# A decoder layer with expert retrieval on one Trainium2 core: token groups in order with carried columns, squares added on VectorE, and the first tabled tile's routes turned before the last scores

## The chip, the core and the metric

The kernel runs on one core of a Trainium2 chip: TensorE (matmuls; PE in the profile, PEld its weight loads), VectorE (DVE), ScalarE (ACT), GpSimd (POOL) and the engine that issues most of the loads (SP), each with its own queue of instructions. They work at the same time and wait for each other on semaphores. The metric is the device time of the whole program in microseconds (us).

## What is computed

One layer over 1024 tokens of width 1024, with 16 meta tokens in front. A mixer (pooling and a short convolution) comes first, then a retrieval: each token picks 8 x 16 of 16384 experts.

```python
def reference(...):
    h = concatenate([meta, x], axis=1)
    xn = rmsnorm(h, norm_mix_g)
    proj = xn @ w_in                       # a | b_gate | c_gate | val, 512 columns each
    ya = rmsnorm(pool_mixer(a, pool_w, pool_scale), norm_a_g)     # windows of 2, 4, 8, 16 tokens
    yb = rmsnorm(b_gate * causal_conv3(c_gate * val), norm_b_g)
    h = (h + concatenate([ya, yb]) @ w_out)[:, 16:]
    xf = rmsnorm(h, norm_ffn_g)
    idx, gates = peer_retrieve(xf, w_query, sub_keys)   # two top-16 of 128 keys, then top-16 of the sums
    h = h + sum_k gates_k * gelu(expert_u[idx_k] . xf) * expert_v[idx_k]
    return rmsnorm(h, norm_final_g)
```

## The kernel before

**Groups.** The mixer works on four groups of 256 tokens, channels on partitions and tokens on columns. `BASE` gives the first column of each group; a group loads 272 columns, its own 256 and the 16 before them, because the pooling windows and the convolution look back. The list `steps` is TensorE's order. For group n it holds six "bcv" steps (two 128-channel pieces of the gates and values each), the sum of squares of the next group's x ("sumsq", a matmul with ones), four "pa" steps (the pooled channels, of the next group), "pool", four "outp" steps with "ynorm" (the sums of squares of y) in the middle, two "turn" steps (transposes), four "query" steps and four "score" steps. A step fills one of four PSUM pairs; ScalarE empties most, VectorE those of outp and ynorm. An fp32 matmul is one instruction in the program and leaves two records in the trace.

**VectorE's filling.** Between its own duties in group n (windows, `conv`, `norm_x`, `conv_gate`, `roots_y`, `add_half`, `norm_h`) VectorE ranks the two tiles of group n - 1. `FILL` says how many us of ranking go to which place ("conv0" to "conv3", "gate", "y", "outp", "query"), and `take` deals out units at the prices in `COST`: four keys units a tile (from L1029 on), candidates, two pairs units, digits, pick, keep. A pick needs 16 ScalarE activations (`pick_places`, L839), which the planner places in ScalarE's queue after a step by `step_at`. What is left is filled with "row" units.

**Tiles.** The eight tiles of 128 tokens go three ways by their rank. Four are gathered: GpSimd fetches one expert row per token and issue (L653) into a ring of eight slots, VectorE takes its dot product (L1153) or adds it up (L1164); these are the row units, 1024 in all. Three are tabled: their gates become a dense table by one-hot matmuls. One is scattered into that table by GpSimd, eight heads of 16 issues (L624). `head_after` says behind which row's issue a head stands in GpSimd's queue; a row's issue waits until the row eight before it is used.

**Table stage.** After the last score, the routes of the three tabled tiles are transposed (`turn_routes`), copied by ScalarE (`turn_out`), and 48 batches of eight tokens follow: VectorE and ScalarE build one-hot columns (L1368, L1372, L952), TensorE multiplies them (L773), ScalarE copies the table out, SP writes it to memory and later reads it back. Every third batch has one row on VectorE; six score tiles of the next stage lie between.

**Dense stage.** 128 tiles of experts: scores of 512 tokens (L760), gelu on ScalarE, the gate from the table on VectorE (L1216), the weighted sum (L806), added up by VectorE (L1222). VectorE's order here is a fixed list, in which the gates and sums stand between the remaining rows and the ranking of the last two tiles; `FIRST_FILL` is the price of what stands before the first gate.

## Time and profile before

| | us |
|---|---|
| median of 3 runs (lowest, highest) | 2604.32 (2603.3, 2606.11) |
| the profiled execution | 2602.52 |
| its span, first to last instruction | 2600.8 |
| TensorE busy | 2507.8 (96%) |
| VectorE busy | 1953.0 (75%) |
| GpSimd busy | 1433.6 (55%) |
| ScalarE busy | 429.7 (17%) |

The times in the rows count from the start of the span. Three stages follow each other: the groups (to 683 us), the tables (to 848) and the dense stage. Read the busy time stage by stage: a share of the whole says little where the stages have different limits. In a timeline row, the bracket gives the idle time before it and what ended it.

### The profile page before, as it was taken

The page shows a single profiled execution, that of the slowest core. Times are in us where ns is not written, and L with a number is a line of the kernel's source. Part 1 is how long each engine was busy: PE and PEld are TensorE (multiplying, and loading weights), DVE is VectorE, ACT ScalarE, POOL GpSimd, SP SyncE. Part 2 cuts the span into 40 slices and gives each one's busy share as a digit, 9 for nine tenths or more (in the row PEclk, how much of TensorE's full clock was granted, in tenths as well). Part 3 has the DMA queues.
Part 4 walks back from the last instruction along what each step waited for, and adds up shares of the span by engine and source line. Part 5 has one row for each costly group of instructions (what it writes and reads, how often), then busy time and mean ns, then how long its engine had stood idle before and what let it go on. Part 6 is the DMA issues. An engine that isn't in the chain of part 4 may idle for free.

```text
span 2600.8 us, 24114 instructions
## 1 busy us (share of the span) xinstructions
PE 2507.8 (96%) x7657; PEld 1378.0 (53%) x7657; DVE 1953.0 (75%) x4210; ACT 429.7 (17%) x789; POOL 1433.6 (55%) x1169
## 2 busy tenths in 40 slices
PE   8999999989888999999999999999999999999998
PEld 7687786866766444444444444444444444444443
DVE  3307778787699688687888777769787786978788
ACT  1211333212688000010010100000000000000001
POOL 0000267778411257666666767667676676767664
PEclk9999999999999999999999999999999999999998
DMA  8453785876678979989999999999999999999997
GB/s 317 183 185 140 269 307 141 263 237 160 196 225 238 337 286 384 402 314 412 374 383 400 374 418 370 389 394 407 417 399 402 377 378 410 402 420 392 409 407 275
DMA packets 288062, 857.88 MB, mean 330 GB/s; under 512 B 42048, under 2 KB 99392, under 8 KB 273344
## 3 DMA queue, kind: packets, MB, share of 16 engines
q0 software_dynamic: 167184, 541.73, 55.5%
q1 hardware_dynamic: 108400, 289.45, 29.5%
q10 hardware_dynamic: 12352, 25.17, 2.6%
q8 instruction: 61, 1.00, 0.1%
q14 instruction: 65, 0.53, 0.1%
HBM read 807.94 MB, written 48.30 MB: 329 GB/s over the span
## 4 chain that ended last, share of the span: by engine, by line
PE 42%; POOL 21%; DMA 20%; issue 8%; DVE 5%; ACT 4%; ACTq 0%; DVEq 0%; SPq 0%; POOLq 0%
POOL ring L653 17%; PE pairs L806 14%; PE pairs L760 12%; DMA ring<-in_expert_v,idx 11%; PE pairs L673 9%; DMA ring<-in_expert_u,idx 7%; POOL gate_tables L624 4%; PE pairs L718 3%; PE pairs L692 1%; ACT arena L952 1%; PE pairs L773 1%; DVE arena L1164 1%; ACT arena L976 1%; ACT pick_all L839 1%; DMA arena<-gate_tables 1%
## 5 line engine op out<-in xcount | busy, mean ns | idle before, releaser
L653 POOL DMA_INDIRECT ring<-in_expert_u,idx x512 | 641.1, 1252 | 654.9 <-DVE dots L1153 382.1
L806 PE MATMUL pairs<-arena 128*128 128x512 f32 x2048 | 887.8, 595 | 18.4 <-DVE arena L1216 14.8
L760 PE MATMUL pairs<-arena 128*128 128x512 f32 x2048 | 882.5, 592 | 0.0
L1153 DVE CUSTOM_DVE_ANT_0 junk<-ring,xf 128x1024 bf16<-128x1024 f32 x512 | 612.6, 1222 | 184.5 <-DMA ring<-in_expert_u,idx 181.5
L653 POOL DMA_INDIRECT ring<-in_expert_v,idx x512 | 575.1, 1123 | 298.3 <-DVE arena L1164 142.9
L806 PEld LDWEIGHTS pairs<-arena 128*128 128x128 f32 x2048 | 390.2, 191 | 513.5 <-issue 508.6
L760 PEld LDWEIGHTS pairs<-arena 128*128 128x128 f32 x2048 | 388.6, 190 | 486.5 <-issue 486.5
L1164 DVE SCALAR_TENSOR_TENSOR arena<-ring,arena 128x1024 f32<-128x1024 f32 x381 | 474.0, 1282 | 105.8 <-DMA ring<-in_expert_v,idx 104.5
L673 PE MATMUL pairs<-arena 128*128 128x256 f32 (+1 forms) x1792 | 402.2, 387 | 5.4 <-ACT arena L909 4.2
L673 PEld LDWEIGHTS pairs<-arena 128*128 128x128 f32 x1792 | 342.0, 191 | 63.4 <-ACT arena L909 4.9
L960 ACT ACTIVATE arena<-pairs 128x512 f32<-128x512 f32 x128 | 76.2, 597 | 1153.4 <-PE pairs L760 1113.9
L624 POOL DMA_INDIRECT gate_tables<-gate,place x128 | 210.7, 1646 | 57.3 <-issue 40.4
L1164 DVE SCALAR_TENSOR_TENSOR xf<-ring,arena,xf 128x1024 f32<-128x1024 f32 x126 | 156.1, 1282 | 31.1 <-DMA ring<-in_expert_v,idx 31.1
L718 PE MATMUL pairs<-arena 128*128 128x512 f32 x256 | 114.7, 606 | 7.4 <-ACT arena L887 7.4
L773 PE MATMUL pairs<-arena 128*128 128x128 f32 x768 | 93.6, 281 | 29.1 <-ACT arena L976 22.9
L1216 DVE TENSOR_TENSOR arena<-arena 128x512 f32<-128x512 f32 x128 | 87.3, 686 | 37.2 <-DMA arena<-gate_tables 20.1
L773 PEld LDWEIGHTS pairs<-arena 128*128 128x128 f32 x768 | 90.4, 196 | 35.2 <-issue 24.5
L1372 DVE TENSOR_SCALAR arena<-iota,arena 128x128 f32<-128x128 f32 x384 | 101.5, 342 | 10.1 <-PE pairs L773 10.0
L1222 DVE TENSOR_TENSOR arena<-arena,pairs 128x512 f32<-128x512 f32 x128 | 87.0, 680 | 17.3 <-PE pairs L806 16.7
L839 ACT ACTIVATE pick_all<-digit,place 128x256 bf16<-128x256 f32 x128 | 80.6, 731 | 39.7 <-DVE digit L1097 39.7
L718 PEld LDWEIGHTS pairs<-arena 128*128 128x128 f32 x256 | 49.6, 194 | 67.9 <-issue 62.4
L632 POOL DMA_DIRECT2D xf<-xf_scratch x4 | 2.5, 626 | 131.5 <-DMA xf_scratch<-arena 131.5
(160 smaller groups left out, 1108.6 us busy)
## 6 DMA issues: line engine op xcount, KB each, us to landing
arena<-in_w_all SPq DMA_DIRECT2D x80, 1024.0 KB, 5.8
arena<-in_uT SPq DMA_DIRECT2D x128, 512.0 KB, 7.3
arena<-in_expert_v SPq DMA_DIRECT2D x128, 512.0 KB, 9.5
arena<-gate_tables SPq DMA_DIRECT2D x32, 1024.0 KB, 9.4
gate_tables<-arena SPq DMA_DIRECT2D x11, 2048.0 KB, 10.4
gate_tables<-junk ACTq DMA_DIRECT2D x4, 2048.0 KB, 12.6
ring<-in_expert_u,idx POOLq DMA_INDIRECT x512, 8.8
ring<-in_expert_v,idx POOLq DMA_INDIRECT x512, 8.9
```

The lines of the kernel that those rows point to most:

```text
L624: nc.gpsimd.indirect_dma_start(out=g_flat, out_offset=bass.IndirectOffsetOnAxis(ap=place[:, k:k + 1], axis=0), in_=gate[:, k:k + 1], in_of ...
L653: nc.gpsimd.indirect_dma_start(out=ring[:, r % RING, :], out_offset=None, in_=expert_u if table == "u" else expert_v, in_offset=bass.Indir ...
L673: last = nc.tensor.matmul(out_, w[:, k, c * P:(c + 1) * P], xn[:, k, :], start=(k == 0), stop=(k == KD - 1))
L718: last = nc.tensor.matmul(pair[:, q * 512:(q + 1) * 512], yT[:, NG * (1 - half) + k, t * P:(t + 1) * P], w_out[q].rearrange("p k n -> p (k ...
L760: last = nc.tensor.matmul(score_bank[x], uslot[:, x % USLOTS, k * P:(k + 1) * P], xfT[:, k, :], start=(k == 0), stop=(k == KD - 1))
L773: last = nc.tensor.matmul(g_bank[(2 * b + m) % 4][:, q * KEYS:(q + 1) * KEYS], hots[:, c, 0, 4 * m + q, :], hots[:, c, 1, 4 * m + q, :], s ...
L806: last = nc.tensor.matmul(o_bank[n % 4], gated[:, x % GSLOTS, t * P:(t + 1) * P], vrows[:, j, half * 512:(half + 1) * 512], start=(j == 0) ...
L839: last = nc.scalar.activation(pick_hot[:, a], digit[:].rearrange("p h s k -> p k (h s)"), ACT.Square, scale=32.0, bias=place16[:, a:a + 1])
L1153: nc.vector.tensor_tensor_reduce(out=junk[:, r % 2, :], in0=row, in1=xf[:, t % 2, :], scale=1.0, scalar=0.0, op0=ALU.mult, op1=ALU.add, ac ...
L1164: nc.vector.scalar_tensor_tensor(out=to[:, k % 2, :], in0=row, scalar=weight[:, k:k + 1], in1=h2 if k == 0 else to[:, k % 2, :], op0=ALU.m ...
L1216: nc.vector.tensor_tensor(s, s, gtab[a // GJ % 2][:, :, a % GJ, :], ALU.mult).then_inc(w_ready, 1)
L1372: last = nc.vector.tensor_scalar(hots[:, c, 1, t, :], iota[:], routeT[:, 1, k:k + 1], routeT[:, 2, k:k + 1], ALU.is_equal, ALU.mult)
```

## The change

Seven edits go together.

- The groups are taken in token order. Groups 1 to 3 load and multiply 256 columns; the 16 older columns are copied from the group before (ScalarE for the pooled channels, VectorE for the convolution's last two).
- VectorE adds up the squares: `add_x` leaves two of eight slices for "sumsq", `add_y` one of four for each half of "ynorm". TensorE's two steps now wait for VectorE.
- "sumsq" stands after the fifth bcv step instead of the fourth, and the squares that feed it one step earlier in ScalarE's queue.
- `FILL` moves ranking between places, and the pick of a "y" stretch now follows "pool" in ScalarE's queue.
- Heads: three behind the first stretch of rows and five behind the second, where it was four and four.
- The first tabled tile's routes are normalised within VectorE's last query stretch (unit "route"), transposed in a new TensorE step between the last query and the first score, and copied by ScalarE there. VectorE's first two one-hot batches no longer wait for the scores.
- `FIRST_FILL` goes from 26 to 42.

```diff
-BASE = (512, 0, 256, 768)
+BASE = (0, 256, 512, 768)
-FILL = [[(f"conv{g}", 4.0) for g in range(4)] + [("gate", 4.0), ("y", 15.0), ("outp", outp), ("query", query)]
-        for outp, query in ((0.0, 0.0), (10.0, 70.0), (10.0, 72.0), (0.0, 62.0))]
+FILL = [[(f"conv{g}", 4.0) for g in range(4)] + [("gate", gate), ("y", y), ("outp", outp), ("query", query)]
+        for gate, y, outp, query in ((0.0, 0.0, 0.0, 0.0), (4.0, 22.0, 10.0, 68.0), (4.0, 22.0, 10.0, 68.0), (0.0, 15.0, 0.0, 66.0))]
-FIRST_FILL = 26.0
+FIRST_FILL = 42.0
...
-        steps += [("bcv", n, i) for i in range(4)]
+        steps += [("bcv", n, i) for i in range(5)]
         steps += [("sumsq", n + 1, 0)] if more else []
-        steps += [("bcv", n, i) for i in range(4, 6)]
+        steps += [("bcv", n, 5)]
...
-        steps += [("query", n, i) for i in range(4)] + [("score", n, i) for i in range(2 * GT)]
+        steps += [("query", n, i) for i in range(4)]
+        steps += [] if more else [("route", n, 0)]
+        steps += [("score", n, i) for i in range(2 * GT)]
...
+        def width(n):
+            return COLS if n == 0 else GW
...
-                    "gate": ("bcv", n, 5), "y": ("ynorm", n, 0) if n < GRPS - 1 else ("turn", n, GT - 1), "outp": ("ynorm", n, 0)}[where]
+                    "gate": ("bcv", n, 5), "y": ("pool", n, 0) if n < GRPS - 1 else ("turn", n, GT - 1), "outp": ("ynorm", n, 0)}[where]
...
+                if n == GRPS - 1:
+                    to_rank.insert([u[0] for u in to_rank].index("digits", 12) + 1, ("route", 0, 0))
...
-                sp.dma_start(xnT[n % 2], hT[:, :, BASE[n]:BASE[n] + COLS]).then_inc(xT_loaded[n], 16)
+                sp.dma_start(xnT[n % 2][:, :, 0:GW], hT[:, :, BASE[n] + META:BASE[n] + COLS]).then_inc(xT_loaded[n], 16)
...
-            head_after = [rows_by[1 + 2 * h // HEADS] + RING - 1 for h in range(HEADS)]
+            head_after = [rows_by[1 if h < 3 else 2] + RING - 1 for h in range(HEADS)]
...
+                    parts = KD if n == 0 else 2
+                    for k in range(parts):
...
+                        elif n > 0 and k == 0:
+                            pe.wait_ge(x_added, n)
+                        last = nc.tensor.matmul(pair[:, 0:width(n)], ones[:], sq[:, k, 0:width(n)], start=(k == 0), stop=(k == parts - 1))
...
-                    pe.wait_ge(squares, n + 1)
+                    pe.wait_ge(y_added, n + 1)
                     for c in range(2):
-                        for k in range(NG):
-                            last = nc.tensor.matmul(pair[:, c * GW:(c + 1) * GW], ones[:], sq[:, c * NG + k, 0:GW],
-                                                    start=(k == 0), stop=(k == NG - 1))
+                        last = nc.tensor.matmul(pair[:, c * GW:(c + 1) * GW], ones[:], sq[:, c * NG, 0:GW], start=True, stop=True)
...
+                elif kind == "route":
+                    pe.wait_ge(d_gates, 1)
+                    for m in range(3):
+                        last = nc.tensor.transpose(pair[:, m * P:(m + 1) * P], route[:, m, 0, :], ident[:])
...
-                if kind == "bcv" and i == 2 and n + 1 < GRPS:
+                if kind == "bcv" and i == 1 and n + 1 < GRPS:
                     square_x(n + 1)
...
+                    if n > 0 and i == 0:
+                        nc.scalar.activation(abuf[n % 2][:, :, 0:META], abuf[(n - 1) % 2][:, :, GW:COLS], ACT.Copy)
...
+                if n + 1 < GRPS:
+                    nc.vector.tensor_copy(c[:, META - 2:META], c[:, COLS - 2:COLS])
+                dve.drain()
+            def add_x(n):
+                dve.wait_ge(x_squared, n + 2)
+                nc.vector.tensor_tensor(sq[:, 0:4, 0:GW], sq[:, 0:4, 0:GW], sq[:, 4:8, 0:GW], ALU.add)
+                dve.drain()
+                nc.vector.tensor_tensor(sq[:, 0:2, 0:GW], sq[:, 0:2, 0:GW], sq[:, 2:4, 0:GW], ALU.add).then_inc(x_added, 1)
...
+            def add_y(n):
+                dve.wait_ge(squares, n + 1)
+                s = sq.rearrange("p (c k) t -> p c k t", c=2)[:, :, :, 0:GW]
+                for c in range(2):
+                    nc.vector.tensor_tensor(s[:, c, 0:2], s[:, c, 0:2], s[:, c, 2:4], ALU.add)
+                dve.drain()
+                nc.vector.tensor_tensor(s[:, :, 0], s[:, :, 0], s[:, :, 1], ALU.add).then_inc(y_added, 1)
...
                     conv(n, g)
+                    if g == 2 and n + 1 < GRPS:
+                        add_x(n + 1)
...
                 fill(n, "y")
+                add_y(n)
                 roots_y(n)
...
-            dve.wait_ge(d_exped, 1)
-            normalise(route[:, 2, 0, :].rearrange("p (h k) -> p h k", h=HEADS), HEADS).then_inc(d_gates, 1)
-            dve.wait_ge(act_emptied, ACT_STEPS)
...
             for b in range(BATCHES):
                 c = b % HOTBUFS
-                if b % (P // HOTS) == 0:
-                    dve.wait_ge(turned_out, b // (P // HOTS) + 1)
+                if b == 0:
+                    act_has("route", GRPS - 1, 0)
+                    dve.wait_ge(pe_step, full(("query", GRPS - 2, 3)))
...
+                elif b == 1:
+                    dve.wait_ge(pe_step, full(("query", GRPS - 1, 3)))
+                elif b == 2:
+                    dve.wait_ge(act_emptied, ACT_STEPS)
```

The planner deals out the units anew. Before, rows 0 to 21 were used in group 1, 22 to 46 in group 2, 47 to 55 in group 3 and 56 to 71 in the table stage; now it is 0 to 26, 27 to 54, 55 to 61 and 62 to 77. In groups 1 and 2 the "y" stretch has a second keys unit of the next tile, and the "outp" stretch has pick, keep and a third keys unit; in group 3 the "gate" stretch is empty.

GpSimd's queue at the two stretches of rows: `ring<-in_expert_u,idx` are the gathered rows, `gate_tables<-gate,place` the scatters. Before:

```order
L632 DMA xf<-xf_scratch 128x1024
L653 DMA ring<-in_expert_u,idx 128x1024 x30
L624 DMA gate_tables<-gate,place 8388608x1 x64
L653 DMA ring<-in_expert_u,idx 128x1024 x25
L624 DMA gate_tables<-gate,place 8388608x1 x64
L653 DMA ring<-in_expert_u,idx 128x1024 x73
```

And now:

```order
L643 DMA xf<-xf_scratch 128x1024
L664 DMA ring<-in_expert_u,idx 128x1024 x35
L635 DMA gate_tables<-gate,place 8388608x1 x48
L664 DMA ring<-in_expert_u,idx 128x1024 x28
L635 DMA gate_tables<-gate,place 8388608x1 x80
L664 DMA ring<-in_expert_u,idx 128x1024 x65
```

One head of 16 scatters moved from the first batch to the second, and the second batch stands behind 63 rows instead of 55.

TensorE's queue in group 1, from the bcv steps to the last output step (`arena,ones` are the two sums of squares). Before:

```order
L673 MATMUL pairs<-arena 128x272 x64
L685 MATMUL pairs<-arena,ones 128x272 x8
L673 MATMUL pairs<-arena 128x272 x32
L692 MATMUL pairs<-arena 128x272 x16
L703 MATMUL pairs<-arena 128x256 x4
L718 MATMUL pairs<-arena 128x512 x16
L708 MATMUL pairs<-arena,ones 128x256 x8
```

And now:

```order
L684 MATMUL pairs<-arena 128x256 x80
L699 MATMUL pairs<-arena,ones 128x256 x2
L684 MATMUL pairs<-arena 128x256 x16
L706 MATMUL pairs<-arena 128x256 x16
L717 MATMUL pairs<-arena 128x256 x4
L731 MATMUL pairs<-arena 128x512 x16
L722 MATMUL pairs<-arena,ones 128x256 x2
```

The sum of squares of x went behind one more bcv step, both sums went from eight matmuls to two, and the columns from 272 to 256.

TensorE's queue at the end of the groups, from the last transposes to the first one-hot products. Before:

```order
L724 MATMUL pairs<-ident,arena 128x128 x16
L673 MATMUL pairs<-arena 128x256 x128
L741 MATMUL pairs<-arena 128x128 x32
L750 MATMUL pairs<-ident,route 128x128 x3
L773 MATMUL pairs<-arena 128x128 x32
```

And now:

```order
L737 MATMUL pairs<-ident,arena 128x128 x16
L684 MATMUL pairs<-arena 128x256 x128
L750 MATMUL pairs<-ident,route 128x128 x3
L758 MATMUL pairs<-arena 128x128 x32
L787 MATMUL pairs<-arena 128x128 x32
```

The three transposes of the routes moved from behind the scores to ahead of them.

## Rows read from the trace of the kernel before

**Rows 1.** Stages: PE, PEld, DVE, ACT, POOL busy us (count), PEclk, DMA share, GB/s

```profile
520.00:683.00 163.00, 149.08 (x617) 114.22 (x615) 121.57 (x522) 44.95 (x71) 123.59 (x83) 0.95 0.64 188
683.00:849.00 166.00, 136.07 (x876) 109.24 (x877) 153.20 (x480) 138.94 (x324) 21.23 (x17) 0.98 0.79 236
...
910.00:2590.00 1680.00, 1667.15 (x3872) 736.65 (x3870) 1346.19 (x1906) 112.46 (x182) 1112.41 (x940) 1.00 0.98 386
```

**Rows 2.** Chain of waits, groups 0 and 1: start, us, engine, line, records

```profile
59.65 3.67 PE pairs L685 x16
63.32 14.67 PE pairs L673 x64
...
263.42 3.47 PE pairs L708 x16
```

**Rows 3.** Timeline of TensorE, group 3: start, us, line, count, idle before

```profile
570.83 3.44 PE L718 MATMUL pairs<-arena 128*128 128x512 f32 x4 [5.09 <-ACT arena L887]
576.55 13.98 PE L718 MATMUL pairs<-arena 128*128 128x512 f32 x28 [2.28 <-ACT arena L887]
...
593.82 13.90 PE L718 MATMUL pairs<-arena 128*128 128x512 f32 x32
...
675.20 7.38 PE L741 MATMUL pairs<-arena 128*128 128x128 f32 x64 [1.21 <-ACT arena L912]
```

**Rows 4.** Timeline of GpSimd around the two scatter batches

```profile
498.83 1.21 POOL L653 DMA_INDIRECT ring<-in_expert_u,idx  x1 [0.30 <-issue]
...
534.80 1.62 POOL L624 DMA_INDIRECT gate_tables<-gate,place  x1 [0.30 <-issue]
...
655.59 1.99 POOL L624 DMA_INDIRECT gate_tables<-gate,place  x1 [0.30 <-issue]
...
667.95 1.00 POOL L653 DMA_INDIRECT ring<-in_expert_u,idx  x1 [0.30 <-issue]
```

**Rows 5.** Timeline of VectorE, group 1, first convolution to root step

```profile
200.98 0.44 DVE L1261 TENSOR_TENSOR arena<-arena 128x272 f32<-128x272 f32 x1 [5.20 <-ACT arena L898]
...
226.52 1.85 DVE L1237 RECIPROCAL arena<-arena 128x272 f32<-128x272 f32 x1 [0.96 <-ACT arena L894]
...
233.98 0.76 DVE L1275 TENSOR_TENSOR arena<-arena 128x256 f32<-128x256 f32 x2 [2.15 <-ACT arena L898]
...
241.32 0.76 DVE L1275 TENSOR_TENSOR arena<-arena 128x256 f32<-128x256 f32 x2 [1.74 <-ACT arena L898]
...
249.71 0.88 DVE L1029 MAX8 tops<-arena 128x8 f32<-128x128 f32 x4
...
266.91 0.29 DVE L1284 CUSTOM_DVE_ANT_0 arena<-pairs,ident 128x128 f32<-128x128 f32 x1 [11.89 <-PE pairs L708]
```

**Rows 6.** Costliest groups: an add or product over 512 columns on VectorE

```profile
L1216 DVE TENSOR_TENSOR arena<-arena 128x512 f32<-128x512 f32 x128 | 87.3, 686 | 37.2 <-DMA arena<-gate_tables 20.1
```

**Rows 7.** Timeline of VectorE from tile 3's keep to the first dense gate

```profile
500.63 0.28 DVE L1139 TENSOR_TENSOR shift<-best 128x128 f32<-128x128 f32 x1
...
672.30 1.23 DVE L1153 CUSTOM_DVE_ANT_0 junk<-ring,xf 128x1024 bf16<-128x1024 f32 x1 [8.07 <-DMA ring<-in_expert_u,idx]
...
685.11 1.23 DVE L1368 TENSOR_TENSOR arena<-iota,arena 128x1024 f32<-128x1024 f32 x1 [10.73 <-ACT arena L942]
...
703.16 1.21 DVE L1153 CUSTOM_DVE_ANT_0 junk<-ring,xf 128x1024 bf16<-128x1024 f32 x1
...
872.67 2.50 DVE L1216 TENSOR_TENSOR arena<-arena 128x512 f32<-128x512 f32 x4 [13.72 <-DMA arena<-gate_tables]
```

**Rows 8.** Timeline of TensorE at the start of the dense stage

```profile
847.81 27.63 PE L760 MATMUL pairs<-arena 128*128 128x512 f32 x64
...
882.37 24.27 PE L806 MATMUL pairs<-arena 128*128 128x512 f32 x56 [2.53 <-DVE arena L1216]
909.51 5.85 PE L806 MATMUL pairs<-arena 128*128 128x512 f32 x13 [2.87 <-DVE arena L1222]
```

**Rows 9.** Waits of TensorE from 1500 us on: total us, times, longest

```profile
PE pairs L806 <- DVE arena L1216: 12.3, 4, 3.9
```

More of the change, by code:

```diff
@@ L324, in program @@
         ACT_STEPS = evictor.count("act")
-        COST = {"keys": 6.8, "cands": 1.4, "pairs": 6.2, "digits": 3.7, "pick": 5.4, "keep": 1.2, "spread": 1.5, "row": 1.35}
+        COST = {"keys": 6.8, "cands": 1.4, "pairs": 6.2, "digits": 3.7, "pick": 5.4, "keep": 1.2, "spread": 1.5, "route": 1.0, "row": 1.35}
         PLACES_US = 10.0
@@ L680, in _ @@
                 if kind == "sumsq":
-                    for k in range(KD):
-                        if k % NG == 0:
-                            pe.wait_ge(x_squared, n + 2 if n or k else 1)
-                        last = nc.tensor.matmul(pair[:, 0:COLS], ones[:], sq[:, k, :], start=(k == 0), stop=(k == KD - 1))
+                    parts = KD if n == 0 else 2
+                    for k in range(parts):
+                        if n == 0 and k % NG == 0:
+                            pe.wait_ge(x_squared, 2 if k else 1)
+                        elif n > 0 and k == 0:
+                            pe.wait_ge(x_added, n)
+                        last = nc.tensor.matmul(pair[:, 0:width(n)], ones[:], sq[:, k, 0:width(n)], start=(k == 0), stop=(k == parts - 1))
                 elif kind == "pa":
@@ L691, in _ @@
                             pe.wait_ge(xn_ready, KD * n + k + 1)
-                        last = nc.tensor.matmul(pair[:, 0:COLS], w[:, k, i % 2 * P:(i % 2 + 1) * P], xnT[n % 2][:, k, :],
+                        last = nc.tensor.matmul(pair[:, 0:width(n)], w[:, k, i % 2 * P:(i % 2 + 1) * P], xnT[n % 2][:, k, 0:width(n)],
                                                 start=(k == 0), stop=(k == KD - 1))
@@ L696, in _ @@
                     for c in range(2):
-                        last = chunk(pair[:, c * 512:c * 512 + COLS], w, c, xnT[n % 2])
+                        last = chunk(pair[:, c * 512:c * 512 + width(n)], w, c, xnT[n % 2][:, :, 0:width(n)])
                 elif kind == "pool":
@@ L918, in _ @@
                         act.dma_start(xfT_d[:, :, c:c + P], xnT[n % 2][:, :, t * P:(t + 1) * P]).then_inc(xfT_kept[n], 16)
+                elif kind == "route":
+                    nc.scalar.activation(routeT[:, :, 0:P], pair[:, 0:3 * P].rearrange("p (m k) -> p m k", m=3), ACT.Copy).then_inc(act_emptied, 1)
                 elif kind == "score":
@@ L1191, in unit @@
                     normalise(gate[:].rearrange("p (h k) -> p h k", h=HEADS), HEADS).then_inc(s_gates, 1)
+                elif kind == "route":
+                    dve.wait_ge(d_exped, 1)
+                    normalise(route[:, 2, 0, :].rearrange("p (h k) -> p h k", h=HEADS), HEADS).then_inc(d_gates, 1)
                 elif kind == "gates":
@@ L1260, in conv @@
                 c, v = projb[:, 2 * g, :], projb[:, 2 * g + 1, :]
-                nc.vector.tensor_tensor(c, c, v, ALU.mult)
+                new = slice(COLS - width(n), COLS)
+                nc.vector.tensor_tensor(c[:, new], c[:, new], v[:, new], ALU.mult)
                 dve.drain()
```

42 lines of the change are left out of this document (22 added, 20 removed).

## The prediction, before the changed kernel ran

> **What bounds the kernel now.** I read the table of stages first. The dense stage (910 to 2590 us) has TensorE busy 1667 of 1680 us, and the group stage before it still has 149 of 163 us in its last group; the table stage between them (683 to 849) has only 136 of 166, with VectorE at 153 [rows 1]. So TensorE is the bound in the first and the last stage and VectorE in the middle one. The dense stage starts when the tables are out, with the same matmuls behind it whenever that is. What ends the table stage earlier moves the end of the program, as long as the gathered rows are as far along by then. So I place the end of the table stage first, then ask what the dense stage does with it.
>
> **Matmuls taken away.** A record over 272 columns takes 14.67 / 64 = 0.229 us, one over 256 columns 3.47 / 16 = 0.217 [rows 2]. In each of groups 1 to 3, the first projection and the six pair steps are 256 records, so the narrower columns save 256 x 0.012 = 3.2 us a group. The sum of squares for x goes from 16 records (3.67 us) to 4 (0.87): 2.8 us, three times. The sum of squares for y does the same, 3.47 to 0.87: 2.6 us, four times. That is 3 x 6.0 + 4 x 2.6 = 28.4 us of TensorE time, and it all lies on the path, since TensorE's rows there follow each other without a hole.
>
> **The hole in the last group.** The first two output steps of group 3 could begin when the pooling step ends (570.83 - 5.09 = 565.7) and are over at 590.5: 24.9 us, where the next two take 13.9 [rows 3]. The 11 us are two waits of 5.09 and 2.28 us for ScalarE's scaled copies, which wait for VectorE's gates, and the clock that they cost: the granted share in that stretch is 0.95 against 1.00 later [rows 1, 3]. VectorE is late there because GpSimd's first scatter batch (64 issues) kept row 30 from being issued before 498.83 [rows 4]. With 48 issues that batch is one head shorter, 33.3 us by the second batch, and VectorE has no ranking left between the two pairs of gates of this group. I take the hole as closed, but for 0.7 us at the root step: 10.4 us gained.
>
> **The new wait at the root step.** Today the root step of y waits for ScalarE alone. Now it also waits for VectorE's add_y, which stands behind the longer "y" stretch. For group 1 I count VectorE from its first convolution (200.98) to TensorE's root step (263.42) [rows 2, 5]. Of these 62.4 us TensorE gives back 5 x 0.43 (pair steps, 32 records each) + 2.8 + 0.4 = 5.3, so add_y must be over 57.1 us after that point. VectorE's own chain there ends at 266.91 - 11.89 = 255.02, which is 54.0 us, of which 0.96 + 2.15 + 1.74 are waits: 49.2 us of work [rows 5]. New are one ranking unit (249.71 to 255.02: 5.3), add_x (an add over 1024 and one over 512 columns; 512 columns take 0.69 [rows 6], so about 2.0) and add_y (three adds over 512, about 2.1), with 0.2 for the carried columns; and 1.7 us that norm_x still waits for its root. Together 60.5, so TensorE waits 3.4 us. For group 2 I take the same; the bounds for the two together are 0 and 13, since VectorE enters group 2 some 2 to 3 us later by the end of group 1's rows. Queued behind this wait are the other two output steps and the projection. Beside it I count back 0.9 us a group that TensorE now waits at the transposes, since VectorE's ranking pick, which held the last output adds, finds its ScalarE part done. Sum at the end of the scores: 28.4 + 10.4 - 6.8 + 1.8 = 33.8, so 682.6 [rows 3] becomes 648.8.
>
> **The turned routes.** VectorE stands idle 10.73 us before the first one-hot batch at 685.11 [rows 7]: 2.5 us after the scores, it still waits for a transpose and a copy. With the routes turned ahead of the scores, two of the batches are built while TensorE does the scores, and the third can start 1.2 us after them. By VectorE that is worth 6 us, by ScalarE's half of a batch, which still starts behind the last score copy, 4. I book it at nothing, because of the next step.
>
> **The second scatter batch.** Five heads now stand behind the issue of row 62, which needs row 54 used. Before, the last 25 rows ahead of that batch were issued from 498.83 to 534.80, when VectorE had used row 46, and 64 scatters took 133.2 us to 667.95, or 33.3 us a head [rows 4]. Row 54 is used now, by my count, at about 497: VectorE reaches the end of tile 3's ranking some 32 us sooner than its present 501 [rows 7] (13 by the two groups ahead, 9 by a punctual start, 6 by a unit that went into the output stretch, the rest by the earlier pick), near 469. Of the twenty rows behind it eight are ready; the other twelve are issues at 1.44 us (25 in 36 us before), the first four at the slow 2.29, and 4.7 us from the last issue to its use: some 27 us. Then 1.6 us to issue row 62, 5 x 33.3 = 166.5 us of scatters, and 0.3 + 4.35 us to the use of row 63, as long as the first row behind the batch needed before (667.95 to 672.30): 670 [rows 4, 7]. VectorE wants row 63 at its sixth batch. Six batches took 685.11 to 703.16 [rows 7]; four of them, 12 us, from 650 on make 662. So the table stage waits 8 us for GpSimd, and the route's gain with it is used up. From the row of the sixth batch to the end of the stage it was 847.8 - 703.2 = 144.6 us [rows 7, 8]; 670 + 144.6 = 814.6, which is 33.2 us sooner. The scatters cost nothing today, since the row that waits for them is wanted only at the very end of the groups.
>
> A scatter takes 1.62 us and 0.30 to the next, but 1.99 beside VectorE's dot products [rows 4]. The Trainium skill (SBUF — State Buffer, "SBUF: two separate sides") says that GpSimd and VectorE share one pair of ports by an exclusive lock, taken by VectorE's two-port modes and by its operations with two inputs in SBUF. Read so, the change adds such operations beside the scatters; the trace shows the slow pitch beside the dot products alone.
>
> **The dense stage.** The table arrives 13.72 us after VectorE ran out of work [rows 7], and TensorE then waits 2.53 us for the second table and 2.87 us for the first sum, which stands behind VectorE's ranking [rows 8]. FIRST_FILL at 42 puts two more ranking units and four more rows into that idle time (some 16 us, just what it holds), and the first sum then comes sooner: 2.9 us. Later TensorE waits 12.3 us in four places for a gate that VectorE did not reach because it waited for rows [rows 9]; with 78 rows used at the end of the tables instead of 72, and ten instead of six before the first gate, each eight tiles carry about 1% fewer rows, and part of this goes. Against it, these rows travel while the tables do. Bounds: 18 us gained (all of these waits and some clock), 8 lost; I take 8 gained, nearer to the few waits that are sure to shrink.
>
> **Sum.** The profiled execution took 2602.5 us, 1.7 more than its span and 1.8 under the median: 2602.5 - 33.2 - 8 = 2561.
>
> **Rivals.** (A) VectorE bounds the groups: add_y is late by 8 us rather than 3.4 in groups 1 and 2, TensorE's clock falls in these holes as it did at 0.95, and VectorE's later end carries over to row 54. For it: VectorE is left with no slack in either group. Price 14 us: 2575. (B) Row 63 is not late, since the rows of group 2 come faster; then the route gives its 4 us, the tables end at 810, and the dense waits go in full: 2547. (C) The dense stage takes gain back: transfers fill it at a share of 0.98 and 386 GB/s [rows 1], and ten rows of 0.52 MB pulled forward are 13.5 us of them, in the way of the tables that TensorE waits for. Without the 8, and with 8 lost: 2577. (D) All 80 scatters run at the slow pitch of 2.29 us, 17 us more: 2578. That is what the rule on the shared ports would make of it. (E) The slower one: GpSimd's second batch decides. If row 54 is used as late as row 46 is now plus eight rows, at 541, five heads end at 709, row 63 comes at 714, and the tables end at 858, ten later than today, though every group was shorter; with nothing gained behind it, 2613. It decides from about 530 on. Against it: VectorE's rows of group 2 no longer wait for a scatter.
>
> **Chances.** Forecast 0.58, A 0.13, B 0.10, C 0.09, D 0.05, E 0.05. A, B, C and D are all faster; E alone is slower. The range from 2543 to 2588 takes in A to D and the bounds of the dense stage, and leaves out E and worse cases of A. A run of this kernel can be told from another at about 0.2%, 5 us: faster 0.93, same 0.02, slower 0.05.
>
> **What would show it.** In the changed profile: 256-column records throughout groups 1 to 3; a wait of a few us for the new adds before the root steps of groups 1 and 2, none before the first output steps of group 3; the scores over near 649; a VectorE wait of some 8 us for a gathered row in the sixth one-hot batch, just behind the 80th scatter; the last table matmul near 815; and fewer than four waits for gates in the dense stage. If the scores end at 649 but the tables after 830, the scatter step was wrong; if the tables end near 815 and the program does not end near 2560, the dense step was.

## The result: half of the forecast gain, and the profile after

The changed kernel takes 2580.5 us (2574.7 to 2585.4, four runs) beside 2603.8 of the kernel before; the ratio is 0.9918, 95% interval 0.990 to 0.9936. The forecast was 2561: the direction was right, 23 us came instead of 42. The profiled execution took 2585.4 us, with a span of 2583.3 (before 2602.5 and 2600.8).

The table of stages of the changed kernel (busy us of TensorE, weight loads, VectorE, ScalarE, GpSimd with their counts, TensorE's granted clock, DMA share, GB/s), to be held against [rows 1]:

```profile
520.00:683.00 163.00, 150.69 (x700) 120.23 (x699) 128.21 (x556) 62.00 (x116) 129.21 (x81) 0.98 0.58 155
683.00:849.00 166.00, 135.61 (x799) 102.43 (x798) 147.80 (x483) 120.86 (x280) 34.93 (x31) 0.97 0.84 253
910.00:2590.00 1680.00, 1657.20 (x3855) 732.71 (x3853) 1327.21 (x1824) 116.31 (x189) 1092.42 (x928) 0.99 0.97 383
```

TensorE's timeline (start, us, line, what, count, idle time before and what ended it) gives the places where time was to be won. L758 are the scores that close each group:

```profile
183.01 7.38 PE L758 MATMUL pairs<-arena 128*128 128x128 f32 x64 [1.21 <-ACT arena L931]
...
241.16 13.90 PE L731 MATMUL pairs<-arena 128*128 128x512 f32 x32
258.73 2.04 PE L722 MATMUL pairs<-arena,ones 128*128 128x256 f32 x4 [3.67 <-DVE arena L1318]
260.56 15.82 PE L731 MATMUL pairs<-arena 128*128 128x512 f32 x32
...
343.17 7.38 PE L758 MATMUL pairs<-arena 128*128 128x128 f32 x64 [1.21 <-ACT arena L931]
...
509.67 7.38 PE L758 MATMUL pairs<-arena 128*128 128x128 f32 x64 [1.21 <-ACT arena L931]
...
656.58 7.38 PE L758 MATMUL pairs<-arena 128*128 128x128 f32 x64 [0.88 <-ACT arena L931]
...
696.55 7.89 PE L787 MATMUL pairs<-arena 128*128 128x128 f32 x48 [8.21 <-DVE arena L1423]
...
831.00 3.73 PE L787 MATMUL pairs<-arena 128*128 128x128 f32 x32
834.57 27.63 PE L774 MATMUL pairs<-arena 128*128 128x512 f32 x64
...
874.71 33.18 PE L820 MATMUL pairs<-arena 128*128 128x512 f32 x72 [8.10 <-DVE arena L1239]
908.98 20.87 PE L820 MATMUL pairs<-arena 128*128 128x512 f32 x48 [1.09 <-DVE arena L1245]
```

From score row to score row, group 3 takes 146.9 us (656.58 - 509.67), 162.6 before: the hole of [rows 3] is closed. Groups 1 and 2 take 160.2 and 166.5, beside 163.3 and 163.7 before: almost nothing won, with the new wait at the root step (L722) in each. In group 2 TensorE also waits 2.55 us for weights at 360.0, which the kernel before does not:

```profile
PE pairs L684 <- DMA arena<-in_w_all: 2.5, 1, 2.5
```

Behind that wait its granted clock is 0.72 from 358 to 364 us. A second run of the same kernel (t8 below) waits 1.77 us there, stays at 1.00 and takes 162.1 us for group 2, so some 4 us of this group belong to the profiled run alone.

The scores end at 664.0 (before 682.6), and the dense scores start at 834.57, 13.2 us before those of [rows 8]. The table stage, cut by the turned routes, is nevertheless 5.4 us longer than before; its hole is the 8.21 us at 696.55.

VectorE's timeline shows what that hole waits for (484.20 is the end of tile 3's ranking, 518.18 the use of row 54, 691.85 that of row 63, in the sixth one-hot batch):

```profile
484.20 0.29 DVE L1157 SCALAR_TENSOR_TENSOR idx<-half_i 128x128 uint32<-128x128 f32 x1
...
518.18 1.23 DVE L1173 CUSTOM_DVE_ANT_0 junk<-ring,xf 128x1024 bf16<-128x1024 f32 x1
...
674.36 4.25 DVE L1423 TENSOR_SCALAR arena<-iota,arena 128x128 f32<-128x128 f32 x16
691.85 1.23 DVE L1173 CUSTOM_DVE_ANT_0 junk<-ring,xf 128x1024 bf16<-128x1024 f32 x1 [13.25 <-DMA ring<-in_expert_u,idx]
...
873.87 2.50 DVE L1239 TENSOR_TENSOR arena<-arena 128x512 f32<-128x512 f32 x4 [9.83 <-DMA arena<-gate_tables]
```

and GpSimd's timeline why the row is late: it stands behind the last of 80 scatters (L635), which began when row 62 was issued. The issue at 505.03 is that of row 54.

```profile
505.03 1.25 POOL L664 DMA_INDIRECT ring<-in_expert_u,idx  x1 [0.30 <-issue]
...
521.91 1.62 POOL L635 DMA_INDIRECT gate_tables<-gate,place  x1 [0.30 <-issue]
...
683.61 1.56 POOL L635 DMA_INDIRECT gate_tables<-gate,place  x1 [0.30 <-issue]
685.48 1.00 POOL L664 DMA_INDIRECT ring<-in_expert_u,idx  x1 [0.30 <-issue]
```

So the wait that was forecast at 8 us is 13.3, and it ends at 691.9, not at 670. From the dense scores on, the changed kernel gains 4.3 us (8 forecast): the second gate table is waited for 8.10 us instead of 2.53, a sum near 1126 for 4.3, and the four waits of [rows 9] are gone.

### The profile page after: what moved, and what is told of

Same layout as the page of the kernel before. It is cut to its first block, busy times and chain, and to the rows that moved or that the text cites. A ratio compares the mean times of both kernels' runs of the same rounds, so it can differ in the third digit from the quotient of the medians.

```text
span 2583.3 us, 23989 instructions
## 1 busy us (share of the span) xinstructions
PE 2485.5 (96%) x7573; PEld 1367.0 (53%) x7573; DVE 1967.7 (76%) x4240; ACT 430.4 (17%) x793; POOL 1438.9 (56%) x1169
## 4 chain that ended last, share of the span: by engine, by line
PE 70%; POOL 8%; DMA 8%; DVE 5%; issue 4%; ACT 3%; DVEq 1%; ACTq 0%; SPq 0%
PE pairs L820 27%; PE pairs L774 27%; PE pairs L684 9%; DMA ring<-in_expert_u,idx 6%; POOL gate_tables L635 5%; POOL ring L664 4%; PE pairs L731 2%; PE pairs L706 2%; ACT arena L972 1%; PE pairs L787 1%; DVE junk L1173 1%; ACT pick_all L853 1%; DMA arena<-gate_tables 1%; DMA arena<-in_w_all 1%; ACT arena L996 1%
## 5 line engine op out<-in xcount | busy, mean ns | idle before, releaser
L820 PE MATMUL pairs<-arena 128*128 128x512 f32 x2048 | 887.3, 595 | 14.7 <-DVE arena L1239 8.5
L635 POOL DMA_INDIRECT gate_tables<-gate,place x128 | 210.3, 1643 | 51.1 <-issue 38.7
L1239 DVE TENSOR_TENSOR arena<-arena 128x512 f32<-128x512 f32 x128 | 87.4, 686 | 25.2 <-DMA arena<-gate_tables 14.7
L1245 DVE TENSOR_TENSOR arena<-arena,pairs 128x512 f32<-128x512 f32 x128 | 86.9, 679 | 13.3 <-PE pairs L820 12.2
```

Of the source, the lines that this page charges most:

```text
L635: nc.gpsimd.indirect_dma_start(out=g_flat, out_offset=bass.IndirectOffsetOnAxis(ap=place[:, k:k + 1], axis=0), in_=gate[:, k:k + 1], in_of ...
L820: last = nc.tensor.matmul(o_bank[n % 4], gated[:, x % GSLOTS, t * P:(t + 1) * P], vrows[:, j, half * 512:(half + 1) * 512], start=(j == 0) ...
L1239: nc.vector.tensor_tensor(s, s, gtab[a // GJ % 2][:, :, a % GJ, :], ALU.mult).then_inc(w_ready, 1)
```

## The experiments

Each ratio is to runs of the kernel before on the same chip. From the traces: the end of the scores, the start of the first dense score behind the tables, and the use of row 63 with VectorE's wait for it (a dash: it did not wait; in the kernel before the row behind the second batch is row 55, and that wait of 8 us ends ahead of the scores' end, [rows 7]).

| kernel | scores end | dense scores start | row 63 | ratio (95%) |
|---|---|---|---|---|
| before | 682.6 | 847.8 | - | 1 |
| changed | 664.0 | 834.6 | 691.9, 13.3 | 0.9918 (0.990-0.9936) |
| t8, changed again | 659.8 | 830.2 | 687.5, 13.0 | 0.9921 (0.9892-0.9949) |
| t1, heads 4 + 4 | 670.4 | 830.4 | - | 0.9922 (0.9894-0.995) |
| t2, routes turned late | 657.5 | 837.5 | 682.3, 12.4 | 0.9931 (0.9911-0.9949) |
| t3, before + early turn | 688.1 | 848.1 | - | 0.9986 (0.9971-1.0001) |
| t4, FIRST_FILL 26 | 659.4 | 829.7 | 687.1, 13.1 | 0.9906 (0.9883-0.9928) |
| t5, heads 3 + 4 + 1 | 655.0 | 815.0 | - | 0.9873 (0.9849-0.9898) |
| t6, unit behind the root | 662.5 | 832.1 | 689.4, 12.3 | 0.9938 (0.9915-0.996) |
| t7, t4 + t5 + t6 | 659.2 | 819.5 | - | 0.9864 (0.9839-0.9888) |
| t9, t5 without the adds | 664.3 | 824.2 | - | 0.989 (0.987-0.991) |
| t10, t5, unit behind the transposes | 668.1 | 828.1 | - | 0.9921 (0.9905-0.9937) |
| t11, t4 + t5 | 657.8 | 817.9 | - | 0.9851 (0.983-0.9872) |
| t12, before, heads 3 + 4 + 1 | 678.7 | 844.7 | - | 0.9966 (0.9955-0.9978) |

Two sums hold through this table. Where the routes are turned early and row 63 is in time (t1, t3, t5, t7, t9, t10, t11), the dense scores start 160.0 to 160.3 us behind the scores' end. Where VectorE waits for row 63 in its sixth batch (changed, t4, t6, t8), they start 142.6 to 142.7 us behind that row's use, whatever the scores did. With the routes turned late the stage is 165.2 (before) and 166.0 (t12), so the early turn is worth 5 us, if the row is there.

**t8, the changed kernel again.**

> The changed kernel once more, beside the three that follow, to have them on one chip. The first run's start lost 3 us at half clock in the first projection (end at 23.0 instead of 19.3), which three of four kernels since have shown too. Expected: scores over between 657 and 664, row 63 used 6 to 7 us behind the 80th scatter, last table matmul 142 to 144 us behind that row's use, time 2577 to 2583.

2579.2 us (2577.0 to 2591.9), as expected. Its start, and that of the first run, ran at half clock where the kernel before's profile did not; the stages 15 to 24 us of the kernel before, of the changed one and of t5, a line each in that order:

```profile
15.00:24.00 9.00, 8.59 (x38) 7.16 (x39) 4.80 (x15) 0.79 (x2) 0.00 (x0) 1.00 0.88 365
```

```profile
15.00:24.00 9.00, 7.80 (x22) 6.07 (x23) 4.59 (x13) 0.40 (x1) 0.00 (x0) 0.62 0.87 352
```

```profile
15.00:24.00 9.00, 8.72 (x38) 7.30 (x39) 4.80 (x15) 0.80 (x2) 0.00 (x0) 1.00 0.91 366
```

It is 22 matmul records (24 in t8) instead of 38 in the stretch, 3 to 4 us lost, in some runs of either kernel (0.64 in t3, 1.00 in t6): chance of the run, not the change. A share between is a stretch of which part ran at 1.2 GHz and part at 2.4.

**t1, the split of the heads undone.**

```
- rows_by[1 if h < 3 else 2]
+ rows_by[1 if h < 4 else 2]
```

> The changed kernel with GpSimd's scatters split four and four heads again. Theory S (the second scatter batch ends the table stage): in the changed kernel row 54 is used at 519, five heads end at 685 and row 63 is used at 691.9, after VectorE waited 13.3 us; the last table matmul is 142.7 us behind that. With four heads the first batch ends 33 us later, near 482, where row 35 is wanted at 485, so rows 35 to 54 slip by some 3 to 6 us; the second batch runs from about 526 to 658 and row 63 is there before VectorE asks (676). No wait in the sixth one-hot batch, last table matmul near 820 instead of 834.5, time 2565 to 2570. Rival H (the longer first batch opens the hole before the output steps of the last group again, as in the kernel before): waits of 5 and 2 us there, scores over near 674 instead of 664, time 2575 to 2590.

The wait for row 63 is gone, as theory S had it, and rival H came with it, larger than it was put: the last group's first output steps wait 12.4 us for ScalarE, which waits for VectorE's gates.

```profile
565.25 15.54 PE L731 MATMUL pairs<-arena 128*128 128x512 f32 x32 [12.44 <-ACT arena L901]
```

The two cancel: 2583.3 us, the changed kernel's time, and not theory S's 2565 to 2570. The new split moved the loss from the last group to the table stage.

**t5, a third batch.**

```
- rows_by[1 if h < 3 else 2]
+ rows_by[1 if h < 3 else 2 if h < 7 else 3]
```

> The changed kernel with the scatters in three batches: three heads where they are, four behind row 62's issue, the eighth behind row 69's. Theory S (row 63, which stands behind the second batch, sets the end of the table stage, whatever the scores do): the second batch ends near 650, row 63 waits for nobody, and the stage is as long as with the four/four split, 160 us from the last score. Scores' end unchanged (657 to 664), last table matmul 10 us sooner (818 to 824), time 2567 to 2573. The eighth head runs some 35 us beside the one-hot batches, and the eight rows in the ring cover it. Rival (VectorE and ScalarE set the length of the stage, and the wait for the row is idle time that they would have somewhere else): last table matmul within 3 us of the changed kernel's, time unchanged.

Now neither is late. VectorE uses row 63 at 669.56 without a wait, and TensorE goes through the stage without the 8 us hole:

```profile
647.60 7.38 PE L758 MATMUL pairs<-arena 128*128 128x128 f32 x64 [0.88 <-ACT arena L931]
...
815.00 27.63 PE L774 MATMUL pairs<-arena 128*128 128x512 f32 x64
...
854.82 33.74 PE L820 MATMUL pairs<-arena 128*128 128x512 f32 x72 [7.78 <-DVE arena L1239]
```

2568.8 us beside the 2579.2 of t8 on the same chip; the intervals overlap by 0.0006, but the slowest of t5's six runs (2571.2) is faster than the fastest of t8's (2577.0). By the sums above, the row's lateness cost the changed kernel 834.6 - (664.0 + 160.0) = 10.6 us, in t8 10.4. Theory S stands, its rival falls.

**t12, the split alone on the kernel before.**

> The kernel before with nothing but the scatters in three batches, three heads, four and one. If the first batch is what made VectorE late in the last group, the hole before its first output steps (waits of 5 and 2 us, 11 us with the clock) closes: scores over near 671 instead of 682.6, last table matmul near 836, time 2590 to 2595, so nearly half of the changed kernel's gain is the split's alone. If VectorE is late there for its ranking units, as its plan of before has more of them between the pairs of gates, the hole stays and the time is within 4 us of the kernel before.

```profile
574.04 13.98 PE L718 MATMUL pairs<-arena 128*128 128x512 f32 x28 [2.64 <-ACT arena L887]
```

Of the hole in [rows 3], 5.09 and 2.28 us, one wait of 2.64 is left; 2594.4 us, 0.34% faster, as expected. The scores end at 678.7 and not near 671, since this run lost some 4 us at its start (granted clock 0.62 there). So some 9 us of the changed kernel's 23 are to be had by this line alone.

**t2 and t3, the turned routes taken out, and put in alone.** In t2 the step "route" of the diff is undone, in t3 it is the only edit on the kernel before.

> The changed kernel with the first tabled tile's routes turned after the scores, as in the kernel before. Theory S: row 63 comes at 692 either way. VectorE would start its batches some 2.5 us behind the last score and reach the sixth 18 us later, near 685, still ahead of the row; the wait shrinks from 13 to about 6 us and the time stays within 3 us of the changed kernel's 2580. Rival (the turned routes are worth their 4 to 6 us there): last table matmul near 839, time 2584 to 2587.

> The kernel before with nothing but the first tabled tile's routes turned ahead of the scores. There row 63 is used at 672.3, before the last score, so no scatter is in the way. Theory S: the route's 4 to 6 us come through, last table matmul near 842 to 844 instead of 847.8, time 2598 to 2600 beside 2604. Rival (ScalarE's half of the batches, which starts behind the last score copy, bounds the stage and the turn is worth nothing anywhere): last table matmul 847 or later, time within 2 us of the kernel before.

t2 is inconclusive in time (2585.0 us, in the rival's range, but 0.9931 against 0.9921 with the intervals overlapping), and its reading was spoilt by the edit itself: without the unit for the route the plan uses one row more in the last group, so that row 63 falls on the third batch and not on the sixth; VectorE asked at 670, and waited 12.4 us again. The row that the kernel before uses at 672.3 is row 55, not row 63 as the expectation of t3 has it; row 63 is in time there all the same. In t3 the stage shrinks from 165.2 to 160.0 us, the 5 us that were expected. But the scores end 5.5 us later than in the profile of before, 3 of them from a half-clock start, the rest from a larger hole in the last group, and the time, 2600.2 us, is 0.14% below before, with an interval that reaches no change. Whether the route's unit makes that hole larger stays open.

**t4 and t11, FIRST_FILL at 26, without and with the third batch.**

> The changed kernel with FIRST_FILL at 26 instead of 42. In the changed kernel the first sums start 13.2 us sooner than before, but TensorE then waits 8.1 us for the second gate table (2.5 before) and 4.3 us at 1126 for a sum; in return the four later gate waits of 12.3 us are gone. Theory D (the rows and ranking units pulled ahead of the first sums cause both): the wait for the second table is back under 4 us and the one at 1126 gone, but gate waits of 6 to 12 us come back later in the dense stage; time within 4 us of the changed kernel. Rival (the late second table has nothing to do with it, and the later waits come back): 2585 to 2592.

> The kernel with the scatters of three, four and one heads and FIRST_FILL at 26, the ranking unit where the changed kernel has it. Tables done at 815 to 820 as without FIRST_FILL's change. If the units and rows pulled forward are what holds up the second gate table, TensorE's wait for it is 3 instead of 8 us and the one near 1110 is gone, against three gate waits of 5 to 6 us in all later on: time 2562 to 2568. If the two cancel, 2567 to 2571.

The wait for the second gate table falls from 8.1 to 3.14 us in t4 and from 7.8 to 3.22 in t11, and the one near 1126 is gone. The rows of the transfers (queue, kind: packets, MB, share of 16 engines) in the 40 us behind the last table matmul, first of the changed kernel, then of t4:

```profile
q1 hardware_dynamic: 5868, 9.48, 65.2%
q0 software_dynamic: 1440, 5.24, 32.7%
```

```profile
q1 hardware_dynamic: 6489, 11.74, 79.5%
q0 software_dynamic: 864, 3.15, 19.7%
```

Both moved nearly the same in all, 14.7 and 14.9 MB; with 5.24 MB of gathered rows (q0) instead of 3.15 the other transfers (q1), the tables among them, got 9.48 MB instead of 11.74. The store of the last table does not tell the two apart (17.0 us to landing, 15.6 in t4, but 17.8 in t11). TensorE goes on with the second table 40.1 us behind the first dense score (874.71 - 834.57), in t4 35.2 (864.89 - 829.72), before 34.6 [rows 8].

```profile
864.89 25.74 PE L820 MATMUL pairs<-arena 128*128 128x512 f32 x56 [3.14 <-DVE arena L1239]
```

That is rival C's mechanism. In return the later gate waits come back, 5.4 us in three in t4 (6 to 12 expected) and more than the 5 to 6 expected in t11; TensorE's waits from 915 us on, t11:

```profile
PE pairs L820 <- DVE arena L1239: 11.4, 4, 3.4
```

In sum FIRST_FILL at 26 is better by 0.12 and 0.22% in the two pairs, each within the intervals: the sign is not settled. t11 has the lowest median of all, 2565.9 us, 1.5% below before; t7 (2566.7) cannot be told from it.

**t6 and t10, the wait at the root step moved away.** The first edit is t6's, on the changed kernel, the second t10's, on t5.

```
- (4.0, 22.0, 10.0, 68.0), (4.0, 22.0, 10.0, 68.0)
+ (4.0, 16.0, 16.0, 68.0), (4.0, 16.0, 16.0, 68.0)
...
- (4.0, 22.0, 10.0, 68.0), (4.0, 22.0, 10.0, 68.0)
+ (4.0, 16.0, 10.0, 75.0), (4.0, 16.0, 10.0, 75.0)
```

> The changed kernel with one ranking unit (6.8 us of VectorE) moved from ahead of the adds for y to behind the root step, in groups 1 and 2 alone. The waits of 3.8 and 4.6 us at the root step, with the clock at half behind them, cost 6.5 us each; both should go, so the scores end some 10 to 13 us sooner (646 to 652). Theory S: VectorE's own work until row 54 is the same, so row 54 is used at most 4 us sooner, row 63 too, and the last table matmul moves by 0 to 4 us: time within 4 us of the changed kernel. Rival (the scores' end sets the table stage's): last table matmul and time 10 us sooner.

> The kernel with the scatters of three, four and one heads, and in groups 1 and 2 one ranking unit (6.8 us of VectorE) moved from ahead of the root step to behind the transposes, so neither the root step nor the transposes wait for it. Theory V (VectorE is full in these groups): each group's rows and ranking end as late as before, VectorE enters the next group's convolutions late, and the wait comes back at the pooling or output steps; scores over within 4 us of the kernel without this edit (655 to 660), time 2565 to 2571. Rival (the waits are only misplaced work): both go for good, scores 10 to 13 us sooner, time 2556 to 2560.

In t6 the root step no longer waits, and what the wait cost can be read: the root and two output steps take 1.03 and 13.90 us here, 2.04 and 15.82 in the changed kernel.

```profile
251.17 1.03 PE L722 MATMUL pairs<-arena,ones 128*128 128x256 f32 x4
252.03 13.90 PE L731 MATMUL pairs<-arena 128*128 128x512 f32 x32
...
277.88 3.65 PE L737 MATMUL pairs<-ident,arena 128*128 128x128 f32 x16 [5.05 <-DVE arena L1354]
```

But the transposes behind the next projection steps now wait 5.05 us for VectorE, and those of group 2 as much (where TensorE's weights also come 3.62 us late); the scores end at 662.5, not at 646 to 652. That part of the expectation was wrong, the time (2584.4, no faster) as theory S had it. In t10 the unit stands behind the transposes too, and the wait comes in the next group, three times as long:

```profile
391.08 2.05 PE L699 MATMUL pairs<-arena,ones 128*128 128x256 f32 x4 [14.91 <-DVE arena L1305]
```

Neither expectation had that: 2583.4 us, 0.5% slower than t5. VectorE's rows slid behind the end of the group there (it waits 13.8 us for them up to 400 us, 3.1 in t5). In none of the three places tried does the unit fit without a wait.

**t7, t4 + t5 + t6.**

> All three edits together on the changed kernel: scatters of three, four and one heads, the ranking unit behind the root step, FIRST_FILL at 26. Theory S: with row 63 out of the way the scores' end counts, so both gains add: scores over at 646 to 652, last table matmul at 806 to 812, the second gate table waited for 3 rather than 8 us; time 2552 to 2560, which is what the prediction had for the changed kernel. Rival: only the larger of the two counts, last table matmul at 818 or later, 2566 or slower.

2566.7 us, with the scores over at 659.2 and the dense scores at 819.5: the rival's figures, not theory S's. The gain of the third batch is there, that of the moved unit is not, as t6 explains.

**t9, TensorE sums the squares again.** On t5, without add_x and add_y; narrow columns, token order and turned routes stay.

```
- parts = KD if n == 0 else 2
+ parts = KD
- pe.wait_ge(y_added, n + 1)
+ pe.wait_ge(squares, n + 1)
```

> The kernel with the scatters of three, four and one heads, and all squares summed by TensorE again (16 columns blocks for x and y each, 256 wide), so VectorE's adds for x and y are gone and token order, 256 columns and the turned routes stay. Theory V (in groups 1 and 2 VectorE has no slack, so what it was given there came straight out of TensorE's gain): TensorE pays 2.6 us more for each sum, seven of them, 18 us in all; the waits at the root steps of groups 1 and 2 (3.8 and 4.6, with clock 5 to 7 each) go, since VectorE reaches the root 4 us sooner and TensorE 5 later, and of the 1.6 in group 3 too. Scores over 3 to 6 us later than with the adds, time 2570 to 2576 beside 2569. Rival (the adds give TensorE their 18 us as planned): scores 14 to 18 later, 2583 or slower. A third way: VectorE's 4 us in each group bring the rows and the end forward, and it is faster, 2565 or less.

The time is in theory V's range, but the scores end 9.3 us later than in t5, between theory V's 3 to 6 and the rival's 14 to 18. The score rows of t5, then of t9:

```profile
179.17 7.38 PE L758 MATMUL pairs<-arena 128*128 128x128 f32 x64 [1.21 <-ACT arena L931]
...
338.16 7.38 PE L758 MATMUL pairs<-arena 128*128 128x128 f32 x64 [1.21 <-ACT arena L931]
...
500.07 7.38 PE L758 MATMUL pairs<-arena 128*128 128x128 f32 x64 [1.21 <-ACT arena L931]
```

```profile
185.56 7.38 PE L760 MATMUL pairs<-arena 128*128 128x128 f32 x64 [1.21 <-ACT arena L933]
...
344.37 7.38 PE L760 MATMUL pairs<-arena 128*128 128x128 f32 x64 [1.21 <-ACT arena L933]
...
507.92 7.38 PE L760 MATMUL pairs<-arena 128*128 128x128 f32 x64 [1.21 <-ACT arena L933]
```

Group 1 takes 159.0 us with VectorE's adds and 158.8 without, group 2 161.9 and 163.6. In group 1 the 5.2 us of matmuls that the adds take off TensorE come back whole, as 3.68 us of waiting for VectorE and 1.8 us of slower steps behind it. Group 2 says less: t9's own wait for weights is 2.7 us there, t5's 1.7. Group 0, where VectorE has time, keeps the gain (6.4 us here, about 1 of them the start), and group 3 1.5 us of it. The time is 2573.5 us: the adds are worth 4 to 5 us (0.989 against 0.9873, intervals overlapping), not 18.

## Why the prediction was half right

**Right.** The bound it named for the table stage: the sixth batch's row decides, not the scores. The closed hole (10.4 us, with some 5 for six narrower pair steps and one sum; group 3 is 15.7 shorter). The waits at the root step, 3.4 us forecast; TensorE's waits up to 683 us (total, times, longest) have them at 3.7 and 4.4 in groups 1 and 2, and 1.5 in group 3:

```profile
PE pairs L722 <- DVE arena L1318: 9.6, 3, 4.4
```

Right too: the route's worth by itself, 4 to 6 us (5), and that row 63 would swallow it. The pitch of the scatters: 80 take 163.6 us (521.91 to 685.48), 166.5 forecast, and most of them 1.6 us each. Rival D fell with that. A scatter beside one of the new adds does take longer; the one beside add_y in group 3:

```profile
573.25 1.29 DVE L1316 TENSOR_TENSOR arena<-arena 128x512 f32<-128x512 f32 x2
...
574.03 1.94 POOL L635 DMA_INDIRECT gate_tables<-gate,place  x1 [0.30 <-issue]
```

By the rule on the shared ports (the Trainium skill, SBUF — State Buffer, "SBUF: two separate sides") the new two-input adds could have slowed the scatters. The trace agrees, as far as lying beside each other shows it: the one beside add_x in group 2 took 2.47 us. But only one of the 80 meets an add, so there was little to lose. That the slow pitch stood "beside the dot products alone" was read too narrowly: in the kernel before, a scatter took 2.51 us beside the products of a pick (L1103 and L1107, at 629.48).

**The step that failed: "Row 54 is used now, by my count, at about 497."** It is used at 518.2 in the profiled run, at 512.6 and 513.2 in t4 and t8, and at 507.9 in t5, whose queues are the same up to there. Everything behind it was right in size: from row 54 to row 63's use 172.8 us forecast (1.6 + 166.5 + 4.65), 173.7 measured. So row 63 comes 21.9 us later than forecast, the dense scores start at 834.6 instead of 814.6, and that is 20 of the 24 us by which the profiled execution missed. The other 4 are the dense stage, 8 forecast and 4.3 measured. Three pieces make the 21 us, and part of them is this run's own:

- Group 2's first convolution on VectorE starts 17.2 us sooner than before (358.1 against 375.3); 22 was counted. The half-clock start costs 3 to 4 us; in t5, which starts at 1.00, it begins at 353.2, the 22 us that were counted. The step "TensorE waits 3.4 us" had the wait right and the price too low: 3.67 us of waiting, with 1.0 and 1.9 us more on the steps behind it, 6.6 in all (5.4 in t5).
- From there to the end of tile 3's ranking, the count had 10 us off ("6 by a unit that went into the output stretch, the rest by the earlier pick"). In the profiled run it is 1 us longer, in t8 4 us shorter (3.6 in t5). The stretch, of the kernel before, of the changed one and of t8 (VectorE's busy time is the third number behind the length):

```profile
375.30:500.90 125.60, 123.07 (x502) 93.63 (x501) 101.50 (x460) 39.10 (x67) 98.30 (x61) 1.00 0.66 178
```

```profile
358.10:484.80 126.70, 118.37 (x468) 90.55 (x469) 105.20 (x469) 41.01 (x69) 87.42 (x53) 0.96 0.67 204
```

```profile
358.30:479.90 121.60, 115.00 (x468) 88.44 (x469) 105.19 (x470) 40.27 (x69) 85.57 (x53) 0.99 0.71 211
```

VectorE has 3.7 us more to do here in both runs, chiefly the new adds, and waits 3.3 us for the root of x, which it did not before; the count of row 54 names neither, though that of the root step has both (1.7 us for this root). The pick's wait shrank by 5 us (8 in t8) and that for the root step by 4 (3), as counted. What makes the profiled run longer still is the late weights of group 2: VectorE waits 4.5 us for the eviction of the pair steps (the bcv steps), 0.6 in t8. Time saved on an engine that was behind does not shorten its chain by as much: it catches up with the engine that feeds it.
- The twenty rows behind take 33 us in the profiled run, t4, t5 and t8 (32.5 to 33.3); 27 to 28 were forecast. The twelve issues took 19.9 us (486.40 to 506.28), as counted (20.7). But row 54 is used 11.9 us behind the end of its issue (11.5 in t5, 10.4 in t8), where the count had 4.7, taken from the row behind the scatter batch. So this term is mis-sized in each of these runs. In the profiled run a row landed 10.4 us behind its issue at the median from 486 to 520 us, while the transfers moved 409 GB/s.

So the step is 11 us late even in t5, some 6 in the ranking and 5 in the rows; the other 10 us in the profiled run are its start and its weights.

**The terms of TensorE.** Of the 28.4 us of matmuls taken away, those in group 0 (but for the slow start) and group 3 came through; in groups 1 and 2 most did not. As VectorE's work is ordered there, it had no slack, which the prediction itself wrote as its rival A; A's price was put at 14 us and its effect on row 54 named, but not followed into the sum. (A's late add_y, 8 us, did not come: 3.7 and 4.4.) VectorE's busy time in group 1 (the third number behind the length) goes from 119.5 of 163 us to 136.8 of 160, about half of it seven rows more in these windows (27 instead of 20, 1.2 us each), the rest the adds among others:

```profile
193.00:356.00 163.00, 159.65 (x695) 125.41 (x694) 119.46 (x508) 47.68 (x76) 32.71 (x25) 1.00 0.59 218
```

```profile
190.40:350.60 160.20, 153.90 (x673) 122.59 (x673) 136.76 (x542) 48.03 (x77) 46.21 (x35) 0.98 0.66 248
```

t9 shows this for group 1, t6 and t10 for both. Group 2 has the wait for weights besides; that TensorE's rows follow each other "without a hole" held for the kernel before, and why the weights come late now was not tested. All this cost less than it seems: with row 63 at 692, no earlier end of the scores would have moved the tables.

## What to carry to other kernels

Where two engines run a stage at nearly the same pace, work given from one to the other gains only what the receiver has idle at that place; count its busy time and its waits by stage first. In a queue that serves two kinds of work in a fixed order, an item waits for everything ahead of it: split the long batch (here one head of five was moved behind later rows) before tuning what runs beside it. And when a chain is costed by what it no longer waits for, add what it will wait for once it is on time, and hold one profile against a second of the same kernel before a difference of a few us is given a cause.

## What the hardware showed beyond what was expected

TensorE's wait of 3.67 us at the root step cost 6.6 (6.2 for the 4.41 us in group 2), since the clock fell behind it: the granted share was 0.73 of full speed from 258.5 to 269.5 us, and 1.00 where t6 runs the same steps without a wait (the changed kernel, then t6).

```profile
258.50:269.50 11.00, 10.77 (x21) 5.43 (x22) 8.03 (x16) 0.30 (x1) 0.00 (x0) 0.73 0.28 120
```

```profile
252.00:266.00 14.00, 14.00 (x35) 6.29 (x35) 12.78 (x46) 0.31 (x2) 0.00 (x0) 1.00 0.39 150
```

The same fall at the start of the program, behind a wait of 3.2 us that every run has, came in some runs and not in others, and moves a whole profile by 3 to 4 us; two profiles of one kernel can differ by that before anything is read from them. The Trainium skill (TensorE: Matmul & The Clock Gate, "Part 1: The HAM clock gate") says that the number of slow matmuls at a kernel's start varies from run to run. Here the first matmuls are at 1.00 and the fall comes behind the wait, but it varies too: 0.62 to 1.00 from 15 to 24 us.
